# All kv products first, in two passes over x, ahead of q and the compression MLP

**Profile.** One profiled execution on the slowest core, in us unless ns is written; L12 is line 12 of the kernel. 1 busy time (PEld: TensorE's weight loads), 2 busy tenths in 40 slices (PEclk: granted clock), 3 DMA queues, 4 the chain that ended last, 5 costly groups with the idle time before them and its releaser, 6 DMA issues.

```text
span 724.5 us, 6657 instructions; the slowest of 8 cores (717.9 to 724.5 us)
## 1 busy us (share of the span) xinstructions
PE 607.7 (84%) x2752; PEld 313.6 (43%) x2752; DVE 153.7 (21%) x296; ACT 125.6 (17%) x244; POOL 14.5 (2%) x28
## 2 busy tenths in 40 slices
PE   2999998999998899999999999776677676665755
PEld 2787676777885434555433333222222121111111
DVE  3845348102231433332210001000000000000003
ACT  4722202112223233332120000000000010000002
POOL 0000000000000510000000000000000000000000
PEclk9888888888998859999999999999999999999999
DMA  8798564535456999996999999999999999999991
GB/s 234 266 309 267 151 185 134 148 104 168 156 155 138 304 334 337 351 329 239 324 344 346 348 337 330 344 345 348 334 339 344 340 351 342 331 333 347 344 319 39
DMA packets 31018, 201.79 MB, mean 279 GB/s; under 512 B 3355, under 2 KB 4379, under 8 KB 8908
## 3 DMA queue, kind: packets, MB, share of 16 engines
q1 hardware_dynamic: 30988, 201.36, 84.6%
HBM read 200.77 MB, written 0.58 MB: 278 GB/s over the span
## 4 chain that ended last, share of the span: by engine, by line
PE 53%; DMA 40%; DVE 2%; ACT 2%; issue 1%; POOL 1%; SPq 0%; ACTq 0%; DVEq 0%
PE bank L1093 51%; DMA raw<-w_down 13%; DMA raw_x<-w_down 10%; DMA raw<-w_ff 5%; DMA raw_bias<-w_ff 4%; DMA raw_parts<-w_ff 4%; DMA bias<-tab_scratch 2%; PE bank L1240 2%; DMA raw<-x_t 1%; DVE blocks L992 1%; POOL bias L645 1%; ACT w_hi L666 0%; DVE x_lo L878 0%; ACT x_hi L680 0%; DVE w_lo L856 0%
## 5 line engine op out<-in xcount | busy, mean ns | idle before, releaser
L1093 PE MATMUL bank<-x_lo,w_hi 128*128 128x512 f32 (+1 forms) x224 | 93.5, 418 | 15.6 <-DVE w_lo L889 13.1
L1093 PE MATMUL bank<-raw,x_g 128*64 128x512 f32 x336 | 79.5, 599 | 19.8 <-DMA raw<-w_ff 19.8
L1093 PE MATMUL bank<-x_hi,w_hi 128*128 128x512 f32 (+1 forms) x224 | 92.0, 411 | 0.0
L1093 PE MATMUL bank<-x_hi,w_lo 128*128 128x512 f32 (+1 forms) x224 | 91.9, 410 | 0.0
L1093 PEld LDWEIGHTS bank<-x_lo,w_hi 128*128 128x128 f32 x224 | 48.3, 216 | 30.3 <-DVE w_lo L889 13.1
L1093 PE MATMUL bank<-raw,h_act 128*64 128x512 f32 x160 | 40.3, 625 | 23.3 <-DMA raw<-w_down 23.3
L856 DVE TENSOR_TENSOR w_lo<-raw,w_hi 128x1536 fp32r<-128x1536 f32 (+1 forms) x19 | 31.2, 1644 | 117.5 <-ACT w_hi L666 117.5
L1093 PEld LDWEIGHTS bank<-raw,x_g 128*64 128x64 f32 x336 | 22.1, 136 | 70.7 <-issue 35.6
L1093 PEld LDWEIGHTS bank<-x_hi,w_hi 128*128 128x128 f32 x224 | 48.3, 216 | 8.5
L1093 PEld LDWEIGHTS bank<-x_hi,w_lo 128*128 128x128 f32 x224 | 48.5, 216 | 8.0
L666 ACT ACTIVATE w_hi<-raw 128x1536 fp32r<-128x1536 f32 (+1 forms) x19 | 26.5, 1394 | 113.7 <-PE bank L1093 113.5
(11 more groups left out here) (177 smaller groups left out, 607.2 us busy)
## 6 DMA issues: line engine op xcount, KB each, us to landing
raw<-w_ff SPq DMA_DIRECT2D x42, 1024.0 KB, 32.2
raw<-w_down SPq DMA_DIRECT2D x20, 1024.0 KB, 33.6
raw<-w_q SPq DMA_DIRECT2D x16, 1024.0 KB, 6.0
raw<-w_kv SPq DMA_DIRECT2D x15, 768.0 KB, 12.9
raw<-w_out SPq DMA_DIRECT2D x10, 1024.0 KB, 33.3
raw_v<-w_ff SPq DMA_DIRECT2D x9, 1024.0 KB, 32.5
raw_parts<-w_ff SPq DMA_DIRECT2D x9, 1024.0 KB, 32.4
raw_x<-w_ff SPq DMA_DIRECT2D x8, 1024.0 KB, 25.6
```

The costliest lines, as they stand in the source:

```text
L1093: return nc.tensor.matmul(dst, lhs, rhs, start=start, stop=stop, skip_group_check=True)
```

**Old kernel.**

- time, median of 3 runs: 729.17 us (727.24 to 729.26)
- the profiled execution's own time: 726.43 us
- its span, slowest core (4): 724.5 us; all cores 717.9 to 724.5 us
- TensorE (PE) busy: 607.7 us, 84%
- VectorE (DVE) / ScalarE (ACT) / GpSimd (POOL) busy: 153.7 / 125.6 / 14.5 us
- DMA: 201.79 MB, mean 279 GB/s
- mean granted TensorE clock, slowest core: 0.933

**Task.**

```python
h = rms_norm(x, norm_mix[layer])
proj = h @ w_in[layer] + b_in[layer]
q_a, k_c, v_c, k_s, v_s, k_w, v_w, g_a, q_b, k_b, v_b = split_columns(proj)
...
kc = compress(k_c, pos_k, ck1, ck2)      # blocks of 32 tokens -> gelu(flat @ w1) @ w2
vc = compress(v_c, pos_v, cv1, cv2)
...
o = gblk[..., 0:1] * o_c + gblk[..., 1:2] * o_s + gblk[..., 2:3] * o_w
...
x = x + jnp.concatenate([o_a, o_b], axis=-1) @ w_out[layer]
h = rms_norm(x, norm_ffn[layer])
x = x + (jax.nn.silu(h @ w_gate[layer]) * (h @ w_up[layer])) @ w_down[layer]
```

**Patch.** The products of kv groups 0 and 1 are made together in a first pass over the quarters of x, those of groups 2, 3 and b in a second pass, after each part of which a quarter of x is free. Then come q 0, q 1, the compression MLP, q 2 with the gates, and q 3. x lies in four quarters; blocks, biases, masks and probabilities take the places of quarters of x, and places for weights are opened at other times. The table is saved and the biases are loaded at other points of the queue, and PSUM banks are dealt out anew.

```diff
         unit("kv", 0, part)
         if part == 0:
             steps.append(("tables", 0))
-    steps.append(("own", 0))
-
-    unit("kv", 1, 0)
-    steps.append(("spread", 0))
+        if part == 3:
+            steps.append(("spread", 0))
+        unit("kv", 1, part)
+        steps.append(("own", part))
+        if part == 3:
+            steps.append(("turn_rstd", 0))
+    steps.extend([("kv_out", n) for n in (0, 1, 2, 3, 4, 5)])
+
+    for part in range(4):
+        unit("kv", 2, part)
+        if part < 3:
+            unit("kv", 3, part)
+            unit("b", part)
+        if part == 1:
+            steps.append(("blocks", 0))
+        if part == 2:
+            steps.append(("blocks", 1))
+    unit("b", 3)
+    steps.extend([("kv_out", n) for n in (V_S, V_S + 1, K_W)])
+    unit("kv", 3, 3)
+    steps.extend([("kv_out", K_B), ("turn_v", 0), ("kv_out", V_B), ("turn_v", 1), ("kv_out", K_W + 1), ("kv_out", V_W)])
     unit("q", 0, 0)
-    unit("kv", 1, 1)
-    steps.extend([("kv_out", n) for n in (0, 1, 2)])
     unit("q", 0, 1)
-    unit("kv", 1, 2)
-    steps.append(("turn_rstd", 0))
+    steps.extend([("turn_v", 2), ("kv_out", V_W + 1)])
     unit("q", 0, 2)
-    unit("kv", 1, 3)
-    steps.append(("blocks", 0))
     unit("q", 0, 3)
-    steps.extend([("kv_out", n) for n in (3, 4, 5)] + [("q_scale", 0)])
-
-    unit("kv", 2, 0)
-    steps.extend([("q_fold", 0), ("blocks", 1)])
+    steps.extend([("turn_v", 3), ("q_scale", 0)])
     unit("q", 1, 0)
-    unit("kv", 2, 1)
-    steps.append(("hidden", 0))
     unit("q", 1, 1)
-    unit("kv", 2, 2)
-    steps.append(("hidden", 1))
-    steps.append(("turn_hidden", 0))
+    steps.extend([("turn_v", 4), ("q_fold", 0)])
     unit("q", 1, 2)
-    steps.append(("compressed", 0))
-    unit("kv", 2, 3)
-    steps.append(("turn_hidden", 1))
     unit("q", 1, 3)
+    steps.extend([("q_scale", 1), ("hidden", 0), ("q_fold", 1), ("hidden", 1), ("turn_hidden", 0)])
+    unit("q", 2, 0)
+    steps.extend([("compressed", 0), ("turn_hidden", 1)])
+    unit("q", 2, 1)
     steps.append(("compressed", 1))
-    steps.extend([("kv_out", n) for n in (V_S, V_S + 1, K_W)] + [("q_scale", 1)])
-
-    for part in range(4):
-        unit("kv", 3, part)
-        if part == 0:
-            steps.extend([("q_fold", 1), ("turn_v", 0)])
-        if part == 1:
-            steps.append(("turn_v", 1))
-    unit("b", 0)
-    steps.extend([("kv_out", n) for n in (V_W, V_W + 1, K_W + 1)])
-    for part in range(1, B_UNITS):
-        unit("b", part)
-    unit("q", 2, 0)
-    steps.extend([("turn_v", 2), ("kv_out", K_B), ("kv_out", V_B)])
-    unit("q", 2, 1)
-    steps.append(("turn_v", 3))
     unit("gate", 0)
     steps.append(("gate_scale", 0))
     unit("q", 2, 2)
-    steps.extend([("gate_fold", 0), ("turn_v", 4)])
+    steps.append(("gate_fold", 0))
     unit("q", 2, 3)
     steps.append(("q_scale", 2))
     unit("q", 3, 0)
+    unit("q", 3, 1)
     steps.append(("q_fold", 2))
-    for part in range(1, 4):
-        unit("q", 3, part)
+    unit("q", 3, 2)
+    unit("q", 3, 3)
     steps.extend([("q_scale", 3), ("q_fold", 3)])
...
+def last_unit_of(part):
+
+    return max(UNIT_AT["kv", 3, part], UNIT_AT["b", part])
+
+
+HEAD_PLACES = [RING + 1 + i for i in range(2)]
+TABLE_PLACE, Q_PLACE = RING + 3, RING + 4
 KV_C_PLACE = RING
-X_PLACES = [RING + 1, RING + 2]
-V_PLACES = [RING + 3, RING + 4]
-BIAS_PLACES = [RING + 5, RING + 6]
-PROB_PLACES = [RING + 7, RING + 8]
-W_PLACES = [RING + 9 + i for i in range((PARTS * 2 * PART - D_MODEL) // UNIT)]
-LATE_PLACES = [KV_C_PLACE] + W_PLACES + X_PLACES + V_PLACES + BIAS_PLACES + PROB_PLACES
-FREE_AT = {**{i: i - RING for i in range(RING)},
-           KV_C_PLACE: step_at("unit", UNIT_AT["kv", 3, 0]),
-           **{place: LAST_SPLIT_AT + i for i, place in enumerate(W_PLACES + X_PLACES)},
+W_PLACES = [RING + 5, RING + 6]
+V_PLACES = [RING + 7, RING + 8]
+BIAS_PLACES = [RING + 9, RING + 10]
+PROB_PLACES = [RING + 11, RING + 12]
+LATE_PLACES = [KV_C_PLACE, TABLE_PLACE, Q_PLACE] + HEAD_PLACES + W_PLACES + V_PLACES + BIAS_PLACES + PROB_PLACES
+FREE_AT = {**{i: i - RING - 2 for i in range(RING)}, Q_PLACE: -1,
+           TABLE_PLACE: step_at("unit", UNIT_AT["kv", 1, 1]),
+           KV_C_PLACE: step_at("unit", UNIT_AT["kv", 2, 3]) + 1,
+           **{place: step_at("unit", last_unit_of(0)) + 0.6 for place in HEAD_PLACES},
+           **{place: step_at("unit", SPLIT_UNITS[-1]) + 1 for place in W_PLACES},
            V_PLACES[0]: step_at("q_fold", 3) + 2, V_PLACES[1]: step_at("q_fold", 3) + 3,
            **{place: step_at("attend", LAST_ITEM[2 * i + 1] + MASK_LAG) + 2 for i, place in enumerate(BIAS_PLACES)},
            **{place: step_at("attend", N_ITEMS - 1 + VALUE_LAG) + 2 + i for i, place in enumerate(PROB_PLACES)}}
+CLOSED_AT = {TABLE_PLACE: step_at("turn_v", 0), Q_PLACE: step_at("q_scale", 0)}
...
-        at = min(free, key=lambda i: free[i])
+        at = min((i for i in free if USED_AT[load] < CLOSED_AT.get(i, len(SCHEDULE))), key=lambda i: free[i])
...
+BIAS_B_LOAD = first_ready_after(step_at("unit", last_unit_of(2)))
+BIAS_LOAD = first_ready_after(step_at("hidden", 1))
+TABLE_LOAD = next(load for load in STREAM if RAW_SLOT[load] == TABLE_PLACE)
...
+        x_hi = [place(f"x_hi{i}", [P, UNIT_KT, SEQ], X_AT + X_SIZE * i, F32R) for i in range(4)]
+        x_lo = [place(f"x_lo{i}", [P, UNIT_KT, SEQ], X_AT + X_SIZE * i + UNIT_KT * SEQ, F32R) for i in range(4)]
+        for i, at in enumerate(HEAD_PLACES):
+            raw_extra[at] = place(f"raw_x{i}", [P, UNIT], X_AT + UNIT * i)
+        blocks = [place(f"blocks{i}", [P, KT, NSA_KV, N_CMP], X_AT + X_SIZE + UNIT * i) for i in range(2)]
+        bias = place("bias", [P, 2 * NSA_QUADS, SEQ], X_AT + X_SIZE)
+        for i, at in enumerate(BIAS_PLACES):
+            raw_extra[at] = place(f"raw_bias{i}", [P, UNIT], X_AT + X_SIZE + UNIT * i)
+        MASKS_AT = X_AT + 2 * X_SIZE
+        bias_b = place("bias_b", [P, 2 * (QUADS - NSA_QUADS), SWA_KEYS], MASKS_AT)
+        bias_c = place("bias_c", [P, 2 * NSA_QUADS, N_CMP], MASKS_AT + 1536)
         stat_min, stat_sum, stat_sink, factor = (
-            place(name, [P, N_ITEMS], X_AT + 5880 + 40 * i)
...
+        V_BANK = [6, 7, 6, 2, 3]
+        Q_BANK = [1, 7, 1, 7]
+        HIDDEN_BANK = [5, 0]
...
+            return [0, 1, 2, 3, 4, 5, 6, 7, 0, 1, 2, 3, 4, 4][n]
...
-        x_free = (unit_done, SPLIT_UNITS[-1] + 1)
-        LATE_FREE = {KV_C_PLACE: [(blocks_made, 2), (cmp_copied, 2)],
-                     **{at: [x_free] for at in W_PLACES + X_PLACES},
-                     V_PLACES[0]: [(kv_scaled, KV_TILES), (v_turned, len(V_TILES))],
-                     V_PLACES[1]: [(kv_scaled, KV_TILES), (q_folded, len(Q_ORDER))],
+        def x_free(part):
+
+            return unit_done, last_unit_of(part) + 1
+
+        parts_free = (unit_done, SPLIT_UNITS[-1] + 1)
+        LATE_FREE = {KV_C_PLACE: [(blocks_made, 2)], TABLE_PLACE: [(tab_saved, 16)], Q_PLACE: [],
+                     **{at: [x_free(0)] for at in HEAD_PLACES},
+                     **{at: [parts_free] for at in W_PLACES},
+                     V_PLACES[0]: [(q_folded, len(Q_ORDER)), (unit_done, UNIT_AT["gate", 0] + 1)],
+                     V_PLACES[1]: [(kv_scaled, KV_TILES), (v_turned, len(V_TILES))],
...
+                if load == BIAS_LOAD:
+
+                    sp.wait_ge(hidden_done, 4)
...
-                    nc.vector.tensor_tensor(own[:, :, :], x_hi[:, :, OWN_TOKENS].bitcast(F32),
-                                            x_lo[:, :, OWN_TOKENS].bitcast(F32), ALU.add).then_inc(own_made, 1)
+                    dve.wait_ge(x_lo_done, n + 1)
+                    nc.vector.tensor_tensor(own[:, UNIT_KT * n:UNIT_KT * (n + 1), :],
+                                            x_hi[n][:, :, OWN_TOKENS].bitcast(F32),
+                                            x_lo[n][:, :, OWN_TOKENS].bitcast(F32), ALU.add).then_inc(own_made, 1)
...
+                order = [(i, c) for i in range(UNIT_KT) for c in range(KV_GROUP)] if g < 2 else \
+                    [(i, c) for c in range(KV_GROUP) for i in range(UNIT_KT)]
+                for i, c in order:
                     k = UNIT_KT * part + i
-                    if w == 0 and i == UNIT_KT // 2:
+                    if w == 0 and (i, c) == (UNIT_KT // 2, 0):
                         pe.wait_ge(lo_done, 1)
-                    for c in range(KV_GROUP):
-                        n = KV_GROUP * g + c
-                        if k == 0 and g == 3:
-                            pe.wait_ge(cmp_copied, 2)
-                        if k == 0 and g == 1:
-
-                            pe.wait_ge(tab_copied, c + 1)
-                        elif k == 0 and g >= 2:
-
-                            pe.wait_ge(kv_scaled, KV_RANK[n - 2 * KV_GROUP])
-                        dst, cs = banks[kv_bank(n)], slice(P * c, P * (c + 1))
-                        mm(dst[:, :], wh[:, i, cs], x_lo[:, k, :], k == 0, False)
```

(92 more changed lines are left out.)

80 lines of the change are left out of this document (33 added, 47 removed).

**Predicted.** TensorE was taken to bound the kernel until the attention ends, the DMA at 344 GB/s from 360 us; waits of -8.5 and +6.0 us gave -2.5 us, hence 726.5 us, range 713 to 737 us.

**After the run.** New time over old: 0.9706, so faster.

| | before | after |
|---|---|---|
| time, median | 729.21 us (727.24 to 729.53, 4 runs) | 708.48 us (706.32 to 726.43, 4 runs) |
| ratio, with its 95% interval | | 0.9706 [0.9654, 0.9758] |
| profiled execution, own time and span of the slowest core | 726.43, 724.5 us | 707.48, 705.7 us |
| spans of the eight cores | 717.9 to 724.5 us | 699.5 to 705.7 us |
| mean granted clock of the eight cores | 0.928 to 0.939 | 0.965 to 0.975 |

The kernel is 2.9% faster where the runs are compared. In two of five executions of the changed kernel one or two pairs of cores had a mean clock of 0.93; they took 723.41 us (not among the 4 of the median) and 726.43 us.

The account below looks back on a forecast made before the run.

Parts of the forecast that it names:

- The clock I take as otherwise unchanged: TensorE's granted clock, taken as the same after the change, half-speed stretch at the start of the attention included; no time assigned.
- the half-speed stretch at the start of the attention: TensorE at half clock as the attention starts; expected to stay, its going being the case for the low end, 713 us.
- The sum of the waits: TensorE's waits until it leaves the attention: 8.5 us removed and 6.0 us added, -2.5 us in all.
- waits of 2.8 and 1.7 us: TensorE's waits in 100 to 120 us, for first outputs and blocks, and ahead of the b units; both to go.
- The wait between the passes: First product after the first pass waits for the own tokens' norm factor and a quarter of them; 4.5 us added.
- the waits for the split behind the short b units: Each kv unit behind a short b unit waits about 0.5 us for its split; 1.5 us added in all.
- The half-clock stretch ahead of the b units: 5 us at half clock, placed by the prediction behind the wait ahead of the b units; half of it, 2.5 us, saved.
- The 1.5 us from earlier bias masks: Bias masks added earlier share less time with a full VectorE; an estimated 1.5 us saved.
- Earlier loads only lengthen the pause of the DMA: Loads drawn ahead of the attention's end gain nothing, as the places at its end stay 17; only the DMA pause grows.
- The way to the other side: Rival: new wait between passes brings a half-speed stretch, dense kv products prolong reduced clock; 6 to 8 us more, 734 us; no separate chance.

**Why the prediction was wrong.**

The prediction was 726.5 us, with 713 to 737 us as its range, from waits alone; measured were 708.48 us. The main cause of the measured gain is TensorE's granted clock: in the profiled executions of the compared sets the kernel before had a stretch at 0.81 of full clock on every core (from 25 to 184 us on the slowest) and the changed kernel had none, and that is worth 16 to 17 us of the 20.7. The price shows inside one later execution of the kernel before, in which four cores with the stretch spanned 724.4 us and four without it 707.5 us, while the changed kernel on the same chip spanned 705.5 us (means of cores). So most of the gain lies in how often the reduced clock came while these runs were made, and nothing in the change is shown to have taken it away; that part is luck as far as the runs tell. In a later set of alternating runs on one chip the medians turned round, 733.9 us for the changed kernel and 726.3 us for the kernel before.

- **"The clock I take as otherwise unchanged."** This is the step that failed. The page before had PEclk 8 over nine slices, and the sum put a change of it at nothing, without a reason. In 20 to 40 us the same kind of product gave 79 records at clock 0.86 and 88 at 1.00, so the clock was a term of the sum, and the largest one, 16 to 17 us. The low end of the range, 713 us, was tied to the other low clock, the half-speed stretch at the start of the attention; that one stayed, 19 to 24 us of it in one piece on each core, before and after.
- **The sum of the waits, -2.5 us.** At equal clock the order brought 2.2 us at the start of the attention (227.9 to 225.7 us) and 2.0 us at the end, so the total is near. By parts: waits of 2.8 and 1.7 us were to go and 4.5 and 1.5 us to come, +1.5 us; TensorE's idle time ahead of the attention went from 8.6 to 9.9 us, +1.2. The wait between the passes, put at 4.5 us, took 4.2, and the waits for the split behind the short b units, put at 1.5 us, took 3.1 (four of about 0.8). The half-clock stretch ahead of the b units, put at -2.5 us, did go, and so did another near 105 us, while one of 3 to 7 us came behind the wait between the passes, which the prediction had only as its rival; together TensorE was busy 3.4 us less. The 1.5 us from earlier bias masks did not come: GpSimd's masks still take 10.4 us within 220 to 240 us, beside the first steps of the attention, as they did in 240 to 260 us before, and from its first score product to the first feed-forward product the attention took 106.6 us before (mean of the four cores at full clock) and 106.8 after (median of eight).
- **Earlier loads only lengthen the pause of the DMA.** Right: shares 0.75 and 0.61 in 280 to 320 us, where 320 to 340 us had 0.67 before (at full clock 0.68 and 0.56 after, and 0.60 in 300 to 320 us before, on core 2 of each), and from 360 us on the same full 340 to 346 GB/s.
- **The way to the other side, 734 us through a clock that stays reduced for longer.** It was named as a way to lose 6 to 8 us. In later runs of the changed kernel a reduced clock came, and cost more: the seven pairs of cores with the lowest mean clock spanned 740.5 us, and the median of those 8 runs was 733.9 us. The way there was another one, as far as is known: those runs have no profile, but in the profiled ones each long stretch at 0.81 was 159 to 164 us long, whatever waits fell into it, and the cores that lost most had several of them.

What sets the stretch off is not settled. The load of VectorE and ScalarE in the opening was tested and is out: with VectorE busy 7.74 and 7.93 of 8 us, one core fell to 0.81 and another in the same execution did not, and the kernel before with groups 0 and 1 in one pass, whose opening is light, had the stretch on none of 16 pairs of neighbouring cores (four runs) on one chip and on 14 of 16 on another. The Trainium skill, "TensorE: Matmul & The Clock Gate", Part 1 (the HAM clock gate), states a peak-current limiter that takes a whole die to 13/16 of the clock (0.8125) within 5 to 20 us of the moment when a third core of that die starts dense products, and holds it while the load lasts. The level agrees with the 0.81 here and the onset with the 24 us at which cores 0 to 5 fell, about 11 us after their first product at 13 us. Three things differ, and there the measurement decides: the cores went down in pairs, not by dies (cores 0 and 1 without 2 and 3); the clock came back at 183 us in the midst of dense products; and in the runs with full clock all eight cores ran such products throughout. By that rule both kernels would have run at 0.81 alike and the change would have been worth its order alone; pairs of cores at equal clock put that at 2 to 3 us.

The changed order may make the stretch rarer: in two later sets of runs on one chip 13 of 52 pairs of cores had it against 45 of 80 in the kernel before, and 7 of 13 executions had at least one such pair against 20 of 20. What in it would do so is not shown. Seven of its pairs in the last set had an even lower mean clock (0.80 to 0.90). No profile of such an execution exists; in profiled executions of its relatives a pair with two stretches had 0.89 to 0.90 and with three 0.86, so they probably had two or more. With its first pass put back, on another chip, the changed kernel had three on four cores, the second within 5 us of the first, and took 746.3 us where the kernel before took 726.9. What brings the next stretch is open.

With groups 0 and 1 made together in the kernel before, q 0 in one piece behind them, the table's products in other banks and the rest nearly as it was, the kernel took 703.86 us where the changed kernel took 712.27 us on the same chip, all cores at full clock but for one run of the changed kernel (753.4 us). Against full-clock cores of the kernel before it starts the attention 7.9 us earlier (227.9 to 220.0 us), with 4.0 us less idle time and 3.9 us less busy time of TensorE. The rest of the change gains too when it stands without the first pass: with the first pass put back in the changed kernel the time was 711.82 us against 715.38 us of the kernel before, at like clocks. Both together bring 2 to 3 us, less than either. The wait of 4.2 us between the passes with the half clock behind it is one thing that the kernel with the first pass alone does not have; whether it is the whole reason was not tested.

**What to carry to other kernels.**

Read the granted clock as a term of the sum, not as a background: where a profile has a stretch below 1.00, price it (here 16 us for about 128 us at 0.81), and look at each core of one execution, since cores that part in the same program and the same run show what the clock alone is worth. A gain of a few per cent in an eight-core kernel that lives on dense products should be measured on more than one occasion and compared by cores at equal clock before the order of the work gets the credit. Put independent work where one pass ends and the next needs its scales: here a wait of 4 us cost its own length and a half-clock stretch of 3 to 7 us behind it.

**What the runs showed of the hardware.**

- Granted clock 0.81 is a level of its own between 1.2 and 2.4 GHz. In its long form each stretch ended 159 to 164 us after it began, in every profiled execution that had one: 23.5 to 183 us, 115 to 278.5 (with the half clock of the attention in its midst), 30 to 190, 195 to 354, 368 to 527, 390 to 549, 415 to 574. Some began 4 us after TensorE was back at full clock (115 us), others with no half clock ahead (195, 390). On another occasion, on the same chip, it came in pieces of about 14 us on some cores and 2 to 28 us on others, also in the feed-forward (0.86 in 360 to 400 us).
- Cores 0 and 1, 2 and 3, 4 and 5, 6 and 7 had it together in every run, whatever the others of their die did; the mean clocks of two such cores were never more than 0.017 apart.
- It costs less than its ratio: fp32r products of 128x512 followed each other every 0.263 us at 0.81 and every 0.227 us at 1.00, a factor of 1.16 where 1/0.81 is 1.23. Where the DMA set the pace, in the feed-forward, a further 160 us of it cost nothing: in one execution of the kernel with the first pass alone and a loaded opening, core 2 had two such stretches (from 30 and from 390 us) and spanned 715.7 us, core 0 had one (from 30 us) and spanned 716.1 us.
- A wait of 4 us (84 to 88 us, between the passes) was followed by half clock for 3 to 7 us on each core of the changed kernel; where other work filled that place, with 0.4 us of idle time in 80 to 100 us, there was none.
